# A hybrid RG-LRU and sparse-attention block on eight cores: the recurrence's work handed out anew among the engines

## The chip, the cores and the metric

The kernel runs on the eight cores of one Trainium2 chip. The cores exchange nothing: each computes 64 of the 512 rows of the output and all that these rows need. A time is the device time of the slowest core in microseconds. A profile is one execution, shown for its slowest core, here core 5. TensorE does the matmuls and transposes, ScalarE (ACT) activations, VectorE (DVE) elementwise work and reductions, GpSimd (POOL) a few masks and products, SyncE (SP) issues nearly all DMAs.

## The reference, cut to what matters

```python
mod = silu(c) @ w_ada + b_ada;  shift, scale, gate = split(mod, 3)
h = rms_norm(x, norm_g) * (1 + scale) + shift                     # 512 x 1024
x_lru, z_lru, q, k_cmp, v_cmp, k_slc, v_slc, k_win, v_win, gates, z_nsa = split(h @ w_in)

xc = causal_depthwise_conv(x_lru, conv_w, conv_b)                 # 4 taps, 512 channels
r, i = sigmoid(blockdiag(xc, w_a) + b_a), sigmoid(blockdiag(xc, w_x) + b_x)
a = exp(-8 * r * softplus(-lam))
h_lru = scan(h = a * h + sqrt(1 - a**2) * i * xc)                 # over the 512 positions
y_lru = rms_norm(h_lru, g_out_lru) * silu(z_lru)

kc, vc = the keys and values of blocks of 32 positions, each through a two-layer gelu network
o = g0 * attend(q, kc, vc) + g1 * attend(q, selected blocks) + g2 * attend(q, window)
y_nsa = rms_norm(o, g_out_nsa) * silu(z_nsa)                      # 8 heads of 64, ALiBi slopes
out = x + gate * (concat([y_lru, y_nsa]) @ w_out)
```

With 512 positions there are eight blocks of 64 and all of them are selected, so the selected and the window branch differ in their keys and values only.

## The kernel before, in words

Each core gets x rotated so that its own 64 rows stand last; `keep` is 1 from the slot on that holds position 0, and 0 ahead of it. Five programs, one for each engine, are written out by hand; an engine does its instructions in the order of its program and waits for semaphores that the others raise. Nothing is planned at run time.

**Start.** SP issues c, the constants, four tiles of x (`xt`), then the weights of the modulation (`ada_w`) and of the first product (`a_raw`). ScalarE computes a tanh of c, a square root on a dummy, which loads that function's table (L339), and then per tile of x the sum of squares and its root (L344, L346). VectorE inverts the root (`normalise`, L589) and scales tiles 0 to 2; ScalarE scales the last (L377). TensorE transposes x (`turn_x`), and VectorE computes the modulation columns (`modulate`, L604) for each of eight chunks k of 128 features.

**Loop over k.** In each of eight steps ScalarE makes the high part of the weights and of h, VectorE the low part, and TensorE does 18 matmuls (L919): high by high, low by high, high by low, for four banks of the recurrence's input (`B_X`) and two of the compressed branch. ScalarE also fills `lru_h` with the convolution's bias times `keep` (L374).

**Keys and recurrence.** ScalarE and VectorE split the key weights (L386, L664). VectorE then copies the four `B_X` banks to `lru_x`, masked (L670), and runs sixteen multiply-adds for the four taps (`conv`, L672). TensorE meanwhile does the key and value product of four tiles of tokens (`kv_high`, `kv_low`), with the gates' small matmuls in between (`gates_of`, L956), the queries (`q_project`), z (`z_project`) and the hidden layer of the compressed branch (`hidden`, L992). ScalarE evaluates the gates (`rg_act`, L397) and the decays (`decay`, L406), and empties the key tiles (`tile_out`, L389). VectorE multiplies the input gate in (L701), sums squares of keys and queries, takes their inverse roots by Newton steps (`rsqrt`, L529), writes `qn` (L748) and `kn` (L752), and makes the factor under the root (`lru_factor`, L732). The hidden layer's bank `B_HID` is the queries' bank `B_Q`, so `hidden(0)` waits for `qn_ready` (L996). ScalarE takes the square root of all four tiles at once between two table loads (L444 to L447), POOL multiplies by the input (L326), and VectorE scans (`lru_scan`, L798).

**Units.** Eight units (branch, pair, key head) follow: scores on TensorE, bias and maximum on VectorE (`add_bias`), exponential on ScalarE (`prob`), the factor on VectorE (`factor`; for unit 1 `factor_column`, L791, with the product on ScalarE), transposes back (`turn`), a copy (`pt_copy`) and the product with the values (`values`). The four scans, z, the gate columns (`gate_rows_of`, L711) and the compressed branch stand between them. The output projection and a short tail end the kernel.

Of the kernel before, what the change touches and what calls it, by code (L numbers as in the profile page):

```python
# [60 lines left out]
def build_program(nc):  # L61
# [20 lines left out]
    def sb(name, shape, at, dt=F32):  # L82
        return nc.alloc_sbuf_tensor_at(name, shape, dt, offset=at)
# [49 lines left out]
    pt = [sb("pt0", [P, KV, T, 256], r_a + 16384), sb("pt1", [P, KV, T, 256], r_t)]  # L133
# [152 lines left out]
    def pool_program(g):  # L286
# [35 lines left out]

        g.wait_ge(ix_ready, CT)
        g.wait_ge(sqrt_ready, 1)
        for ct in range(CT):
            gp.tensor_tensor(lru_c[:, ct, :], lru_c[:, ct, :], lru_h[:, ct, :], ALU.mult).then_inc(lru_in, 1)  # L326

    def act_program(act):
# [6 lines left out]
        sc.activation(lam_e[:], lam_abs[:], ACT.Exp, scale=-1.0).then_inc(lam_exp, 1)  # L335
        act.wait_ge(c_mm, 1)
# [5 lines left out]
        for t in range(T):  # L342
            act.wait_ge(x_in[t], 16)
            sc.activation(sq_out[t][:], xt[:, t, :], ACT.Square, accum_out=ss_x[:, t:t + 1]).then_inc(x_ss, 1)  # L344
            act.wait_ge(x_ss, t + 1)
            sc.activation(root[:, t:t + 1], ss_x[:, t:t + 1], ACT.Sqrt, scale=1.0 / D, bias=eps[:, 0:1]).then_inc(x_root, 1)  # L346
# [7 lines left out]
        def h_parts(k):  # L354
# [16 lines left out]
            if k < CT:  # L371

                act.wait_ge(masks_ready, 1)
                sc.activation(lru_h[:, k, :], keep[:], ACT.Copy, scale=cols_a[:, k, R_CB:R_CB + 1]).then_inc(cb_ready, 1)  # L374

        act.wait_ge(recips, T)
        sc.activation(xt[:, T - 1, :], xt[:, T - 1, :], ACT.Copy, scale=rs_x[:, T - 1:T]).then_inc(x_ready, 1)  # L377
# [5 lines left out]
        for n in range(2):  # L383
# [43 lines left out]
        tile_out(3)  # L427
        rg_act(3)
        decay(2)
# [54 lines left out]
        act.wait_ge(gp_mm, 2)  # L484
        sc.activation(gate_part[:, 0:512], bank(B_GP), ACT.Copy).then_inc(gp_out, 1)
# [3 lines left out]
        sc.activation(vc[:], ps[0:CW, B_CB, 320:320 + P].rearrange("p (k d) -> p k d", k=KV), ACT.Copy, scale=0.5).then_inc(vc_ready, 1)  # L489
        pt_copy(4)  # L490
# [28 lines left out]
    def dve_program(dve):  # L519
# [69 lines left out]
        def normalise(t):  # L589

            dve.wait_ge(x_root, t + 1)
            v.reciprocal(rs_x[:, t:t + 1], root[:, t:t + 1]).then_inc(recips, 1)
            if t == T - 1:
                return
# [36 lines left out]
        normalise(0)  # L631
# [3 lines left out]
        normalise(1)  # L635
        link(v.tensor_tensor(bias0[:], bias0[:], bias_tmp[:], ALU.add))
        normalise(2)
        link(v.tensor_tensor(bias_c[:], bias_c[:], slot_c[:], ALU.add))
        normalise(3)
# [22 lines left out]
        for n in range(2):  # L662
# [607 lines left out]
```

## Time and profile before

| | us |
|---|---|
| median of 3 runs | 134.88 (134.57 to 135.01) |
| the profiled execution's own time | 134.42 |
| its span, first to last instruction, core 5 | 132.3 |
| spans of the eight cores | 130.9 to 132.3 |
| TensorE, VectorE, ScalarE busy on core 5 | 116.0, 111.7, 86.3 |

The span lacks the 2.1 us of the execution that lie around the instructions. Busy times of engines overlap, so they don't add up to the span, and an idle time costs only where the engine is the one that the others wait for. In a timeline each row has its start, its length, the engine, the line of the program and the operation; what stands in brackets is how long the engine was idle before it and what ended that. A matmul's length includes its way through the array, so from one matmul's start to the next is less than the length.

### The profile page before, as it was taken

The page shows a single profiled execution, that of the slowest core. Times are in us where ns is not written, and L with a number is a line of the kernel's source. Part 1 is how long each engine was busy: PE and PEld are TensorE (multiplying, and loading weights), DVE is VectorE, ACT ScalarE, POOL GpSimd, SP SyncE. Part 2 cuts the span into 40 slices and gives each one's busy share as a digit, 9 for nine tenths or more (in the row PEclk, how much of TensorE's full clock was granted, in tenths as well). Part 3 has the DMA queues.
Part 4 walks back from the last instruction along what each step waited for, and adds up shares of the span by engine and source line. Part 5 has one row for each costly group of instructions (what it writes and reads, how often), then busy time and mean ns, then how long its engine had stood idle before and what let it go on. Part 6 is the DMA issues. An engine that isn't in the chain of part 4 may idle for free.

```text
span 132.3 us, 2058 instructions; the slowest of 8 cores (130.9 to 132.3 us)
## 1 busy us (share of the span) xinstructions
PE 116.0 (88%) x712; PEld 79.5 (60%) x712; DVE 111.7 (84%) x266; ACT 86.3 (65%) x162; POOL 9.1 (7%) x22
## 2 busy tenths in 40 slices
PE   2802179999999999999999999999999989999980
PEld 1201067878888887888885556566655647672650
DVE  3868599979899895489999999989987999995391
ACT  3298645866667437880113499988897889999400
POOL 6500000000000000000000000000009500000000
PEclk9999999999999999999999999999999999999997
DMA  2999999999999999999999973999999999950003
GB/s 32 193 305 276 352 354 323 332 328 338 332 325 342 344 331 308 335 287 340 374 332 315 381 255 87 320 275 315 297 317 337 339 302 243 336 218 2 0 0 82
DMA packets 7707, 36.06 MB, mean 273 GB/s; under 512 B 1041, under 2 KB 1425, under 8 KB 5394
## 3 DMA queue, kind: packets, MB, share of 16 engines
q1 hardware_dynamic: 7538, 35.81, 84.4%
q10 hardware_dynamic: 160, 0.13, 0.3%
q8 instruction: 5, 0.08, 0.2%
q14 instruction: 4, 0.03, 0.1%
HBM read 35.68 MB, written 0.26 MB: 272 GB/s over the span
## 4 chain that ended last, share of the span: by engine, by line
PE 68%; DVE 10%; DMA 8%; ACT 7%; issue 2%; SPq 2%; DVEq 0%; ACTq 0%
PE ps L919 26%; DMA xt<-x_rows 8%; PE ps L953 6%; PE ps L945 6%; PE ps L946 5%; PE ps L967 3%; PE ps L1066 3%; PE ps L976 3%; PE ps L987 3%; PE ps L1000 3%; PE ps L1101 3%; DVE sc_sb L780 2%; PE ps L904 2%; PE ps L1058 2%; DVE ada_w L604 2%
## 5 line engine op out<-in xcount | busy, mean ns | idle before, releaser
L919 PE MATMUL ps<-h_hl,a_hi 128*128 128x512 f32 x96 | 24.8, 406 | 0.3 <-ACT h_hl L360 0.3
L919 PEld LDWEIGHTS ps<-h_hl,a_hi 128*128 128x128 f32 x96 | 18.6, 196 | 5.0 <-ACT h_hl L360 1.2
L604 DVE CUSTOM_DVE_ANT_0 ada_w<-ada_w,c_b,cols_sb 128x1024 f32<-128x1024 f32 x16 | 20.5, 1280 | 0.6 <-DMA ada_w<-ada 0.4
L904 PE MATMUL ps<-ident,xt 128*128 128x128 f32 x32 | 6.6, 334 | 9.4 <-DVE xt L596 7.1
L352 ACT ACTIVATE a_hi<-a_raw 128x768 fp32r<-128x768 f32 x7 | 5.9, 848 | 11.0 <-DMA a_raw<-w_a 11.0
L919 PE MATMUL ps<-h_hl,a_lo 128*128 128x512 f32 x48 | 12.8, 401 | 0.0
L945 PE MATMUL ps<-kv_hi,h_hl 128*128 128x512 f32 x32 | 12.6, 393 | 0.0
L946 PE MATMUL ps<-kv_hi,h_hl 128*128 128x512 f32 x32 | 12.5, 390 | 0.0
L904 PEld LDWEIGHTS ps<-ident,xt 128*128 128x128 f32 x32 | 4.8, 168 | 12.5 <-issue 6.6
L326 POOL TENSOR_TENSOR lru_c<-lru_c,lru_h 128x512 f32<-128x512 f32 x4 | 5.2, 1326 | 93.4 <-ACT lru_c L446 93.4
L680 DVE SCALAR_TENSOR_TENSOR lru_h<-lru_x,cols_sb,lru_h 128x512 f32<-128x512 f32 x16 | 10.7, 745 | 0.0
L618 DVE TENSOR_TENSOR a_lo<-a_raw,a_hi 128x768 fp32r<-128x768 f32 x8 | 7.7, 958 | 2.4 <-ACT a_hi L352 2.4
L919 PEld LDWEIGHTS ps<-h_hl,a_lo 128*128 128x128 f32 x48 | 8.7, 189 | 1.7
L953 PE MATMUL ps<-kv_lo,h_hl 128*128 128x512 f32 x32 | 8.0, 397 | 0.0
L1101 PE MATMUL ps<-out_w,y 128*64 128x256 f32 (+1 forms) x48 | 7.4, 453 | 0.0
L1000 PE MATMUL ps<-w,cmp_x 128*62 128x256 f32 x64 | 7.3, 381 | 0.0
L953 PEld LDWEIGHTS ps<-kv_lo,h_hl 128*128 128x128 f32 x32 | 5.8, 188 | 2.4 <-issue 1.2
L945 PEld LDWEIGHTS ps<-kv_hi,h_hl 128*128 128x128 f32 x32 | 6.0, 188 | 2.1 <-issue 0.8
L360 ACT ACTIVATE h_hl<-ps,mod,s 128x512 fp32r<-128x512 f32 x7 | 5.4, 775 | 2.5 <-DVE mod L604 2.5
L401 ACT ACTIVATE lru_c<-ps,hb 128x512 f32<-128x512 f32 x4 | 2.7, 685 | 6.3 <-issue 4.1
L946 PEld LDWEIGHTS ps<-kv_hi,h_hl 128*128 128x128 f32 x32 | 6.0, 188 | 1.2
L394 ACT ACTIVATE k_sq<-ps 128x256 f32<-128x256 f32 x4 | 1.5, 385 | 7.5 <-PE ps L953 7.5
(216 smaller groups left out, 237.8 us busy)
## 6 DMA issues: line engine op xcount, KB each, us to landing
ada_w<-ada SPq DMA_DIRECT2D x16, 512.0 KB, 15.1
w<-w SPq DMA_DIRECT2D x2, 2048.0 KB, 32.9
out_w<-w_o SPq DMA_DIRECT2D x4, 1024.0 KB, 19.1
a_raw<-w_a SPq DMA_DIRECT2D x8, 384.0 KB, 15.8
q_w<-w_q SPq DMA_DIRECT2D x2, 1072.0 KB, 26.2
xt<-x_rows SPq DMA_DIRECT2D x4, 512.0 KB, 8.0
kv_raw<-w_kv SPq DMA_DIRECT2D x2, 1024.0 KB, 19.4
zn_w<-w_z SPq DMA_DIRECT2D x2, 1024.0 KB, 16.0
```

Of the source, the lines that this page charges most:

```text
L352: sc.activation(a_hi[k % A_HL][:], a_raw[k % A_RAW][:], ACT.Copy).then_inc(a_hi_ready, 1)
L360: sc.activation(h_hi[:, k, :], src, ACT.Identity, bias=mod[:, k, 0:1], scale=s1[:, k:k + 1]).then_inc(h_hi_ready, 1)
L604: v.tensor_tensor_reduce(out=r[:, part], in0=r[:, part], in1=c_b[:], scale=0.5, scalar=b_col[:, part, k:k + 1], op0=ALU.mult, op1=ALU.add, ...
L618: v.tensor_tensor(a_lo[k % A_HL][:], a_raw[k % A_RAW][:], a_hi[k % A_HL][:].bitcast(F32), ALU.subtract).then_inc(a_lo_ready, 1)
L680: v.scalar_tensor_tensor(out=lru_h[:, ct, :], in0=lru_x[:, ct, i:i + S], scalar=cols_a[:, ct, R_CW + i:R_CW + i + 1], in1=lru_h[:, ct, :], ...
L904: last = flip(dst[:, t * P:(t + 1) * P], xt[:, t, k * P:(k + 1) * P], ident[:])
L919: return mm(dst, w[k % A_HL][:, m * P:(m + 1) * P], h[:, k, :], start=start, stop=stop)
L945: mm(dst, h_lo[:, k, tok], kv_hi[k // 4][:, k % 4, :], start=(k == 0), stop=False)
L946: mm(dst, h_hi[:, k, tok], kv_hi[k // 4][:, k % 4, :], start=False, stop=False)
L953: last = mm(dst, h_hi[:, k, tok], kv_lo[k // 4][:, k % 4, :], start=False, stop=(k == KC - 1))
L1000: last = mm(ps[w * HD:w * HD + 2 * NCMP, B_HID, 0:HID], cmp_x[w][:, var, j8, KV * var:KV * (var + NCMP)], w1[w][:, j, :], start=(j == 0), ...
L1101: last = mm(ps[e * OWN:(e + 1) * OWN, dst, 0:count], y[:, c0 + ct, :], out_w[(c0 + ct) // 2][:, (c0 + ct) % 2, e * 512 + first:e * 512 + f ...
```

## The change

- The convolution's input is copied from the four banks by ScalarE (`lru_out`), unmasked, and ScalarE also computes the newest tap with the bias from the same bank (`newest_tap`). VectorE masks only three columns ahead of each block of 64 (`clear_edges`) and does three taps. POOL masks one column of the decay at each block's edge, and so what stands ahead of position 0 doesn't enter the scan behind it.
- TensorE's order: the gates come earlier, the low part of key tile 3 and the last gates ahead of the queries.
- ScalarE's square root of the decays, now in two halves with their own semaphore steps, moves ahead of the keys' copies; the scans move ahead of the units but for the last. `lru_factor(1)` now stands ahead of `qn`. The second pair of gate rows moves into and behind the units.
- POOL scales the biases in place of VectorE.
- ScalarE squares two tiles of x before it loads the table of the square root; one root serves both; ScalarE scales tiles 2 and 3.
- `gate_part` is copied behind the compressed keys, and their sum of squares on TensorE comes ahead of `values(0)`. The second buffer `pt1` has another place.

```diff
@@ pool_program
+        g.wait_ge(h_lo_ready, KC)
+        for e in range(2):
+            rows = slice(e * HD, e * HD + HD)
+            gp.tensor_scalar(bias0[rows, :], bias0[rows, :], 0.5 ** (e + 1), None, ALU.mult).then_inc(bias_ready, 1)
+            gp.tensor_scalar(bias_c[rows, :], bias_c[rows, :], 0.5 ** (e + 1), None, ALU.mult).then_inc(bias_ready, 1)
+        g.wait_ge(bias_ready, 4)
+        g.wait_ge(a_ready, 3 * CT)
+        later = lru_d[:, :, OWN:S].rearrange("p c (b s) -> p c b s", s=OWN)[:, :, :, 0]
+        kept = keep[:, OWN - 1:S - 1].rearrange("p (b s) -> p b s", s=OWN)[:, :, 0]
+        link(gp.tensor_tensor(later, later, kept.unsqueeze(1).broadcast_to([P, CT, S // OWN - 1]), ALU.mult))
         g.wait_ge(ix_ready, CT)
-        g.wait_ge(sqrt_ready, 1)
         for ct in range(CT):
+            g.wait_ge(sqrt_ready, ct // 2 + 1)
@@ act_program
+        square(0)
         act.wait_ge(c_mm, 1)
         sc.activation(c_b[:]..., ACT.Tanh, scale=0.5).then_inc(c_tanh, 1)
+        square(1)
         act.wait_ge(eps_ready, 1)
-        sc.activation(root[:, 4:5], eps[:], ACT.Sqrt)
-        for t in range(T): (square of tile t, root of tile t)
+        x_roots(0, 2)
+        square(2)
+        x_roots(2, 3)
+        square(3)
+        x_roots(3, 4)
...
-            if k < CT: (lru_h[:, k, :] = keep * bias)
...
+        x_scale(2)
+        x_scale(3)
         h_parts(0)
...
+        def lru_out(ct):
+            act.wait_ge(xl_done, ct + 1)
+            sc.activation(lru_x[:, ct, 3:S + 3], bank(B_X[ct]), ACT.Copy).then_inc(lru_x_ready, 1)
+        def newest_tap(ct):
+            act.wait_ge(xl_done, ct + 1)
+            sc.activation(lru_h[:, ct, :], bank(B_X[ct]), ACT.Identity, scale=cols_a[:, ct, R_CW + TAPS - 1:R_CW + TAPS],
+                          bias=cols_a[:, ct, R_CB:R_CB + 1]).then_inc(cb_ready, 1)
+        kv_half(0)
+        lru_out(0)
+        lru_out(1)
+        kv_half(1)
+        newest_tap(0)
+        newest_tap(1)
+        lru_out(2)
+        lru_out(3)
+        newest_tap(2)
+        newest_tap(3)
...
         rg_act(0)
+        decay(0)
         rg_act(1)
         tile_out(2)
-        decay(0)
         rg_act(2)
         decay(1)
+        rg_act(3)
+        tile_out(3)
+        decay(2)
         (queries squared, tanh of the gates)
-        tile_out(3)
-        rg_act(3)
-        decay(2)
         decay(3)
+        sc.activation(root[:, 5:6], eps[:], ACT.Sqrt)
+        for n in range(2):
+            act.wait_ge(one_less_a2, n + 1)
+            sc.activation(lru_c[:, 2 * n:2 * n + 2], lru_c[:, 2 * n:2 * n + 2], ACT.Sqrt, scale=0.25).then_inc(sqrt_ready, 1)
         z_copy(0)
+        sc.activation(root[:, 6:7], eps[:], ACT.Exp)
         (k_st, q_st)
-        (table load, square root of lru_c whole, table load)
@@ dve_program
+        def clear_edges(ct0):
+            dve.wait_ge(lru_x_ready, ct0 + 2)
+            edges = lru_x[:, ct0:ct0 + 2, OWN:S].rearrange("p c (b s) -> p c b s", s=OWN)[:, :, :, 0:3]
+            kept = keep[:, OWN - 3:S - 3].rearrange("p (b s) -> p b s", s=OWN)[:, :, 0:3]
+            link(v.tensor_tensor(edges, edges, kept.unsqueeze(1).broadcast_to([P, 2, S // OWN - 1, 3]), ALU.mult))
+        kv_low_part(0); clear_edges(0); kv_low_part(1); conv(0); clear_edges(2); conv(2)
+        key_sum(0); key_sum(1); (c_rep); input_gate(0); cmp_stack(0); gate_row(0, 0); input_gate(1)
+        gate_row(0, 1); cmp_stack(1); key_sum(2); input_gate(2); lru_factor(0); input_gate(3); key_sum(3)
         (queries' reduction, gates)
+        key_scales()
+        lru_factor(1)
         (qn, kn)
+        lru_scan(0)
+        lru_scan(1)
         (k_st, q_st)
+        lru_scan(2)
         add_bias(0)
         add_bias(1)
+        lru_scan(3)
         factor(0)
         factor_column(1)
...
         add_bias(7)
-        lru_scan(1)
+        gate_row(1, 0)
...
-        lru_scan(2)
-        lru_scan(3)
         (y of the recurrence)
+        gate_row(1, 1)
@@ pe_program
         kv_low(0)
         kv_low(1)
-        pe.wait_ge(lru_x_ready, 2)
+        gates_of(0)
         kv_high(2)
-        gates_of(0)
+        gates_of(1)
         kv_low(2)
-        kv_high(3, 0, 2)
-        gates_of(1)
-        kv_high(3, 2, KC)
+        kv_high(3, 0, 3)
         gates_of(2)
+        kv_high(3, 3, KC)
+        gates_of(3)
+        kv_low(3)
         q_project()
-        kv_low(3)
-        gates_of(3)
         z_project(0)
         hidden(0)
...
         turn(5)
-        values(0)
         (kc_ss)
+        values(0)
```

What stands in parentheses in the diff is told in words there.

## Rows read from the trace of the kernel before

**Rows 1.** The page, part 1: busy us, share of the span, instructions.
```profile
PE 116.0 (88%) x712; PEld 79.5 (60%) x712; DVE 111.7 (84%) x266; ACT 86.3 (65%) x162; POOL 9.1 (7%) x22
```
**Rows 2.** The chain of waits in order of time: start us, us, what.
```profile
95.62 1.28 ACT L444
...
97.12 1.80 ACT lru_c L446
...
98.94 1.28 ACT L447
```
**Rows 3.** Busy time by stretch: us, PE, PEld, DVE, ACT, POOL, clock, DMA, GB/s.
```profile
66.90:98.20 31.30, 31.30 (x219) 19.26 (x217) 30.09 (x70) 23.44 (x39) 0.00 (x0) 1.00 0.88 287
98.20:109.20 11.00, 10.52 (x90) 6.17 (x88) 9.76 (x27) 9.09 (x22) 5.19 (x4) 1.00 1.02 325
```
**Rows 4.** Timeline of TensorE, core 5, from the queries on.
```profile
79.49 3.83 PE L976 MATMUL ps<-q_w,h_own 128*64 128x268 f32 x32
83.26 2.11 PE L953 MATMUL ps<-kv_lo,h_hl 128*128 128x512 f32 x8
...
86.31 3.67 PE L987 MATMUL ps<-zn_w,h_own 128*64 128x256 f32 x32
89.82 3.62 PE L1000 MATMUL ps<-w,cmp_x 128*62 128x256 f32 x32
...
108.33 0.96 PE L1046 MATMUL ps<-k_st,q_st 64*128 64x512 f32 x6 [0.48 <-DVE negmax L780]
...
112.97 1.95 PE L1066 MATMUL ps<-pt,v_sb 128*64 128x256 f32 x16
```
**Rows 5.** Groups by line and shape: busy us, mean ns | idle before: the taps.
```profile
L680 DVE SCALAR_TENSOR_TENSOR lru_h<-lru_x,cols_sb,lru_h 128x512 f32<-128x512 f32 x16 | 10.7, 745 | 0.0
```
**Rows 6.** The tile bd: its DMA's issue, and us to its landing.
```profile
L251 SPq DMA_DIRECT2D bd<-w_rg x1: 3563/3563/3563, 37.1 to 37.1; - x1
...
DMA to landing us min/median/max: 28.4/28.4/28.4
```
**Rows 7.** Timeline of ScalarE: the squares of the queries.
```profile
84.77 0.36 ACT L425 ACTIVATE q_sqs<-ps 128x256 f32<-128x256 f32 x1
```
**Rows 8.** Timeline of VectorE from the queries' reduction on.
```profile
85.17 0.42 DVE L740 TENSOR_REDUCE ss_qk<-q_sqs 128x4 f32<-128x256 f32 x1
...
86.34 0.18 DVE L746 SCALAR_TENSOR_TENSOR ss_qk<-ss_qk,w_qk 128x20 f32<-128x20 f32 x1
...
88.89 0.42 DVE L748 TENSOR_TENSOR qn<-ps,rs_qk 128x256 f32<-128x256 f32 x1
...
93.50 1.23 DVE L736 SCALAR_TENSOR_TENSOR lru_c<-lru_c,lru_x 128x1024 f32<-128x1024 f32 x1 [0.16 <-ACT lru_c L412]
```
**Rows 9.** Timeline of TensorE on core 6: the first half of the hidden layer.
```profile
89.50 3.67 PE L1000 MATMUL ps<-w,cmp_x 128*62 128x256 f32 x32 [0.44 <-DVE qn L748]
```
**Rows 10.** Timeline of VectorE in the units: unit 1's column, and kc_st.
```profile
102.08 0.99 DVE L796 TENSOR_TENSOR fac<-fac,gates 128x1 f32<-128x1 f32 x1
...
113.56 0.24 DVE L825 SCALAR_TENSOR_TENSOR kc_st<-ps,gk,kc_st 128x32 fp32r<-128x32 f32 x1
```
**Rows 11.** Timeline of POOL: its four products.
```profile
99.10 5.19 POOL L326 TENSOR_TENSOR lru_c<-lru_c,lru_h 128x512 f32<-128x512 f32 x4 [93.42 <-ACT lru_c L446]
```
**Rows 12.** The tile xt, its first DMA alone: us to landing.
```profile
DMA to landing us min/median/max: 6.1/6.1/6.1
```
**Rows 13.** Timeline of ScalarE, core 5, at the start.
```profile
13.96 1.06 ACT L344 ACTIVATE sq_out<-xt 128x1024 f32<-128x1024 f32 x1 [1.13 <-DMA xt<-x_rows]
...
15.14 0.29 ACT L346 ACTIVATE root<-ss_x,eps 128x1 f32<-128x1 f32 x1
15.74 1.15 ACT L377 ACTIVATE xt<-xt,rs_x 128x1024 f32<-128x1024 f32 x1 [0.30 <-DVE rs_x L592]
```
**Rows 14.** Timeline of TensorE, core 5, at the start.
```profile
16.94 2.18 PE L904 MATMUL ps<-ident,xt 128*128 128x128 f32 x9 [2.30 <-ACT xt L377]
19.39 2.71 PE L919 MATMUL ps<-h_hl,a_hi 128*128 128x512 f32 x6 [0.26 <-ACT h_hl L360]
```

More of the change, by code:

```diff
@@ L335, in act_program, with square, x_roots, x_scale @@
         sc.activation(lam_e[:], lam_abs[:], ACT.Exp, scale=-1.0).then_inc(lam_exp, 1)
+        def square(t):
+            act.wait_ge(x_in[t], 16)
+            sc.activation(sq_out[t][:], xt[:, t, :], ACT.Square, accum_out=ss_x[:, t:t + 1]).then_inc(x_ss, 1)
+        def x_roots(t0, t1):
+            act.wait_ge(x_ss, t1)
+            sc.activation(root[:, t0:t1], ss_x[:, t0:t1], ACT.Sqrt, scale=1.0 / D, bias=eps[:, 0:1]).then_inc(x_root, t1 - t0)
+        def x_scale(t):
+            act.wait_ge(recips, t + 1)
+            sc.activation(xt[:, t, :], xt[:, t, :], ACT.Copy, scale=rs_x[:, t:t + 1]).then_inc(x_ready, 1)
+        square(0)
         act.wait_ge(c_mm, 1)
         sc.activation(c_b[:].rearrange("p (b n) -> p b n", b=2), ps[:, B_C[0]:B_C[0] + 2, :], ACT.Tanh, scale=0.5).then_inc(c_tanh, 1)
+        square(1)
         act.wait_ge(eps_ready, 1)
-        sc.activation(root[:, 4:5], eps[:], ACT.Sqrt)
[L342 to L346, printed above, removed]
+        x_roots(0, 2)
[3 more added lines that the diff above has]
+        x_roots(3, 4)
         def a_high(k):
@@ L381, in act_program, with kv_half @@
             h_parts(k)
-        for n in range(2):
+        def kv_half(n):
             act.wait_ge(kv_in[n], 16)
@@ L589, in normalise @@
         def normalise(t):
[L591 removed]
+            dve.wait_ge(x_root, max(t + 1, 2))
             v.reciprocal(rs_x[:, t:t + 1], root[:, t:t + 1]).then_inc(recips, 1)
[L593 removed]
+            if t >= 2:
                 return
@@ L634, in dve_program @@
         link(v.tensor_scalar(bias_tmp[:], keep[:], -1.0, -MASKED, ALU.add, ALU.mult))
-        normalise(1)
         link(v.tensor_tensor(bias0[:], bias0[:], bias_tmp[:], ALU.add))
-        normalise(2)
         link(v.tensor_tensor(bias_c[:], bias_c[:], slot_c[:], ALU.add))
-        normalise(3)
+        for t in range(T):
+            normalise(t)
         modulate(0, 1)
@@ L661, in dve_program @@
                 v.tensor_scalar(c_silu[:], c_silu[:], 0.5, None, ALU.mult).then_inc(c_ready, 1)
-        for n in range(2):
+        for m, r in enumerate((R_BA, R_BX)):
+            v.tensor_scalar(hb[:, m, :], cols_a[:, :, r], 0.5, None, ALU.mult).then_inc(cols_ready, 1)
+        v.tensor_scalar(gl_half[:], cols_a[:, :, R_GL], 0.5, None, ALU.mult).then_inc(cols_ready, 1)
+        v.tensor_scalar(gn_half[:], cols_a[:, :, R_GN], 0.5, None, ALU.mult).then_inc(cols_ready, 1)
+        for b, r in enumerate((Q_GS, Q_GW, Q_GC)):
+            v.scalar_tensor_tensor(out=gk[:, b:b + 1], in0=cols_b[:, Q_GQ:Q_GQ + 1], scalar=SCALE * (0.5 if b == 2 else 1.0),
+                                   in1=cols_b[:, r:r + 1], op0=ALU.mult, op1=ALU.mult).then_inc(cols_ready, 1)
@@ L737, in lru_factor, with key_scales, lru_scan @@
                                    op1=ALU.mult).then_inc(one_less_a2, 1)
+        def key_scales():
+            dve.wait_ge(k_sum, T + 1)
+            dve.wait_ge(slopes_ready, 9)
+            link(v.scalar_tensor_tensor(out=ss_qk[:], in0=ss_qk[:], scalar=HD * EPS, in1=w_qk[:], op0=ALU.add, op1=ALU.mult))
+            rsqrt(rs_qk[:], ss_qk[:], nt[:])
+        def lru_scan(ct):
+            dve.wait_ge(lru_in, ct + 1)
+            v.tensor_tensor_scan(lru_h[:, ct, :], lru_d[:, ct, :], lru_c[:, ct, :], 0.0, ALU.mult, ALU.add).then_inc(lru_h_ready, 1)
+        key_sum(0)
+        key_sum(1)
+        dve.wait_ge(c_ready, 1)
+        v.tensor_copy(c_rep[:], c_silu[:].unsqueeze(2).broadcast_to([P, KC, 32])).then_inc(rep_ready, 1)
+        input_gate(0)
+        cmp_stack(0)
+        gate_row(0, 0)
+        input_gate(1)
+        gate_row(0, 1)
+        cmp_stack(1)
+        key_sum(2)
+        input_gate(2)
+        lru_factor(0)
+        input_gate(3)
+        key_sum(3)
         dve.wait_ge(q_sqd, 1)
@@ L753, in dve_program @@
                             rs_qk[:, 4 * t:4 * t + 4].unsqueeze(2).broadcast_to([P, 4, HD]), ALU.mult).then_inc(kn_ready, 1)
-        input_gate(3)
-        lru_factor(0)
-        for e in range(2):
-            rows = slice(e * HD, e * HD + HD)
-            v.tensor_scalar(bias0[rows, :], bias0[rows, :], 0.5 ** (e + 1), None, ALU.mult).then_inc(bias_ready, 1)
-            v.tensor_scalar(bias_c[rows, :], bias_c[rows, :], 0.5 ** (e + 1), None, ALU.mult).then_inc(bias_ready, 1)
-        lru_factor(1)
+        lru_scan(0)
+        lru_scan(1)
         for b in range(2):
```

78 lines of the change are left out of this document (20 added, 58 removed).

## The prediction, on record before the changed kernel ran

> **What bounds the kernel now.** I read the busy times first, then the chain of waits, then the busy time by stretch, then the timelines of TensorE, VectorE and ScalarE around the edits. TensorE is busy for 116.0 of 132.3 us [rows 1]. The chain of waits runs over matmuls up to 93.4 us, leaves TensorE for ScalarE, where two table loads and the square root of the decays lie one behind the other, about 4.8 us [rows 2], and comes back to TensorE at 108.3 us. That invites the thought that the recurrence bounds the middle of the kernel. The busy time by stretch contradicts it: between 66.9 and 98.2 us TensorE has 31.30 us of work in 31.30 us, and between 98.2 and 109.2 us it lacks 0.48 us only [rows 3], which is one wait, of the scores at 108.33 us for a bias [rows 4]. So behind 19.4 us the order of TensorE's own work sets the time. No matmul goes or comes with this change. What it can win there is the 0.48 us and a few tenths; what it can lose is any wait that it puts in front of a matmul. I therefore walked TensorE's new order against the moments at which its operands would be there.
>
> **Convolution and masks.** Four masked copies and four of the sixteen taps (10.7 us in all, so 0.67 each [rows 5]) leave VectorE; ScalarE gets eight passes of that size and loses the four bias fills in the loop over k, where it waits for weights anyway. By my walk the last tap of the first pair ends near 64.5 us and that of the second near 69 us, where all sixteen ended at 73.4 us. TensorE asks for the first pair at 66.9 us, since the first gates now come right behind the low part of tile 1. Its weights, issued at 37.1 us, land 28.4 us later, at 65.5 us [rows 6], 1.4 us ahead. Cost nothing, gain nothing: TensorE had waited for none of it. If this cover fails it costs the lateness itself, 0 to 1.5 us. ScalarE's second half of the key weights slips about 1 us behind two copies of PSUM and is still 3 us early. POOL's scaling of the biases and its small mask product lie in time in which POOL has nothing else.
>
> **Queries behind the key tile.** Before, TensorE does the query projection (start 79.49 us), the low part of tile 3, the gates of block 3 and only then the projection of z (86.31 us) and the first half of the hidden layer (89.82 us) [rows 4]. After, the low part and the gates come first: the queries start where 3.77 us (83.26 less 79.49) are left ahead of z, at 86.31 - 3.77 = 82.54 us, and are complete 3.83 us later, at 86.37. TensorE wants the hidden layer, whose bank is that of the queries and which waits for `qn_ready`, still at 89.82 us. It leaves 3.45 us for the chain from the finished queries to `qn`, which used to have 6.5.
>
> That chain, step by step: ScalarE squares the queries, 0.36 us [rows 7], with 0.05 us on either side, so VectorE reduces from 86.82. The reduction (0.42) and the gates' small operation (one like that of L746, 0.18) take about 0.53 us with their overlap, the scales and Newton steps 2.55 us (from 86.34 to 88.89) [rows 8]. Now `lru_factor(1)` stands ahead of `qn`, 1.15 us from start to start (busy 1.23) [rows 8]; its input, the last decay, is done near 89.1, before VectorE reaches it. `qn` itself takes 0.42. Sum: 86.82 + 0.53 + 2.55 + 1.15 + 0.42 = 91.47 us, against 89.82: a wait of **1.65 us** on TensorE, in every core, since nothing behind it can pass. That this wait can be real one sees on core 6, where TensorE stood 0.44 us for `qn` at this very place even in the old order [rows 9]. Bounds: 0.5 us, if the factor were free, and 2.3 us, if ScalarE's fourth tile copy or third decay delays the squares by 0.6.
>
> **Recurrence ahead of the units.** The stretch of ScalarE from [rows 2] moves to about 89 to 94 us and lies under the hidden layer. The scans, 1.2 us each in the groups by line, leave the units' stream except the last, which now stands between the second bias and the first factor. The units start 1.65 us late, with hidden(1) behind hidden(0). In them VectorE gives back the 0.48 us wait, since `factor_column` took 0.99 us for one column [rows 10] while POOL was in its four products of 1.3 us [rows 11]; those are over before the units now, and 0.8 us saved pays for the last scan ahead of the first factor. I take -0.48; bounds -0.6 and +0.3 (the scan uncovered).
>
> **Compressed keys.** `kc_ss` moves ahead of `values(0)`, which starts at 112.97 us [rows 4]; it needs `kc_st`, which VectorE starts at 113.56 us and ends at 113.80 [rows 10]. Before, 1.9 us of values covered that. By shifts: TensorE arrives at 112.97 + 1.65 - 0.48 = 114.14; VectorE, whose second scan is replaced by a gate row of equal length, at about 113.80 + 0.6 = 114.4. I take **+0.35** with what surrounds it; bounds 0 and 0.9. What follows stays in TensorE's shadow: two scans less make the left half of y early, but TensorE reaches it in its own order.
>
> **Start.** The squares now wait for x ahead of the sigmoid of c. On core 5 the first x tile lands 6.1 us after 1.54, at 7.64 us [rows 12]. Then two squares with their reads (1.15 each: the last one started at 13.96 and its root at 15.14 [rows 13]), the tanh (as many elements as a square, so about 1.0), the table load (1.3), a root (0.2), a square, a root and a square: the last root starts near 15.0 us, where it started at 15.14. No gain: the table load used to lie in the time before x was squared. Then ScalarE scales two tiles, not one, at 1.15 us each; the last is ready 0.66 us later, and nine transposes of 2.18 us [rows 14] end near 19.8 us, where the first product started at 19.39. That product's six matmuls run at 0.42 us each, half the later pace, so part of the loss lies in slow time, and two short waits later in the loop absorb some more. I take **+0.35**; bounds -0.4 (x lands 1.5 us earlier) and +1.5 (every early matmul slow for longer).
>
> **Sum**, against the profiled execution's own 134.42 us (span 132.3, 2.1 around it): 134.42 + 1.65 - 0.48 + 0.35 + 0.35 = 136.29. The median of the three runs, 134.88, is 0.46 above that execution; the same runs that give it would give up to 136.75. I name 136.4 us.
>
> **Rivals.**
> *A, the forecast*, 0.50: 136.4, own range 135.8 to 137.2.
> *B, a small loss*, 0.20: the start costs nothing, `kc_ss` doesn't wait and the units give back more than the 0.48, to about -0.8: 134.42 + 1.65 - 0.8 = 135.3, with the median 135.5. For it: VectorE has two scans less behind 113.8 us. Against: TensorE has no other gap to close.
> *C, the shared port*, 0.15: POOL's four products now lie beside the scans. An operation of one column with two SBUF inputs took 0.99 us beside them, where `qn`, of 256 columns, took 0.42 [rows 8, 10]: it seems to have waited for the end of a product. The scans have two SBUF inputs too. If each of the first two waits for one product of 1.3 us, k_st is late for the first scores by about 1.2 us: 137.6. The Trainium skill says in its GPSIMD Engine Reference, section "Key points", that GpSimd shares its SBUF interfaces with VectorE and that they contend where a VectorE instruction has two SBUF inputs; the long one-column row agrees. By that rule alone the time would be C's, without it A's.
> *D, not slower*, 0.15: the chain of waits is right about 93 to 108 us, and the recurrence taken from ScalarE there opens the units, while `qn` comes in time. Place: TensorE's wait at hidden(0). It decides at 0.5 us: below that the 0.48 pays for it, above it can't. It needs the chain of 5.1 us to fit in 3.45. Time: 134.42 - 0.48, by the median 133.9 to 134.9, centre 134.3. For it speaks only the chain; against it every row of the walk.
>
> **How the numbers follow.** A difference of 0.3% (0.4 us) is what can be told from none. B and A lie above 135.3 almost wholly; D gives faster 0.10 and same 0.05; B adds 0.05 to the same. Faster 0.10, same 0.10, slower 0.80. Range 135.2 to 137.8: it leaves out most of D and little above C.
>
> **What would show it.** In the changed profile: TensorE idle before the first hidden matmul, released by VectorE's `qn`, 1.2 to 2 us; the idle before the fourth scores gone; a short idle before `kc_ss`; the first product at 19.6 to 20.3 us; `factor_column` near 0.2 us; scans at 1.2 us (A) or above 2 (C). No idle before hidden(0) would make the prediction wrong, as would a first product ahead of 19 us on the slowest core.

## The result

The changed kernel takes 136.03 us (median of 5 runs, 135.47 to 136.32), the kernel before 134.71 in the same job (134.41 to 135.01): 1.009 times as long, 95% interval 1.006 to 1.012. Predicted were 136.4 us, with a range of 135.2 to 137.8.

Part 1 of the page of after, in the columns of [rows 1] (busy us, share of the span, instructions):

```profile
PE 116.8 (87%) x712; PEld 80.7 (60%) x712; DVE 107.0 (80%) x255; ACT 89.0 (66%) x166; POOL 16.3 (12%) x27
```

VectorE lost 4.7 us of work and POOL won 7.2, as intended, and TensorE has the same 712 matmuls. The end came later all the same. The reason stands in TensorE's timeline on core 0 (start us, us, engine, line; in brackets the idle before it and what ended it), which answers to [rows 4]:

```profile
82.96 3.83 PE L1016 MATMUL ps<-q_w,h_own 128*64 128x268 f32 x32
86.63 3.62 PE L1027 MATMUL ps<-zn_w,h_own 128*64 128x256 f32 x32
92.19 3.67 PE L1040 MATMUL ps<-w,cmp_x 128*62 128x256 f32 x32 [1.94 <-DVE qn L799]
...
100.63 0.96 PE L1085 MATMUL ps<-k_st,q_st 64*128 64x512 f32 x6
...
110.11 0.98 PE L1085 MATMUL ps<-k_st,q_st 64*128 64x512 f32 x6
...
115.18 0.41 PE L1183 MATMUL ps<-kc_m,ones 64*128 64x32 f32 x4 [0.34 <-issue]
```

L1016 is the query projection, L1027 z, L1040 the first half of the hidden layer: it stood 1.94 us for `qn`. The fourth scores (110.11) no longer wait, and the four matmuls of `kc_ss` (115.18) do. The chain of waits of the same core (start us, us, what) shows how `qn` got on the path, and that `lru_factor(1)`, line 764, is on it too, between the last Newton step and `qn`:

```profile
86.84 0.40 ACT q_sqs L465
87.26 0.43 DVE ss_qk L794
87.80 0.19 DVE ss_qk L771
...
90.14 0.19 DVE rs_qk L572
90.36 1.23 DVE lru_c L764
91.62 0.44 DVE qn L799
92.19 3.67 PE ps L1040 x32
```

The two table loads and the root that stood in the chain of before [rows 2] have left it: they now run beside the hidden layer. Nothing was won by that: before, TensorE had work while they ran.

**One measure for all runs.** The time is that of the slowest of eight cores. In many executions of the runs below, in every one of e1, some cores ran with a lower granted clock, so stretches and mean spans are compared on cores at full clock, and times are given for e9, e10 and e11 alone. On such a core the matmuls behind the first `kv_high` follow each other so rigidly that a stretch agrees within 0.03 us between cores wherever the waits in it are the same. From the timelines of TensorE (differences of start times; the last row of stretches runs to the end of the last matmul), in us:

```
stretch from .. to       before after   e1    e2    e5    e6    e9    e10   e11
core read                  1      1     0     7     2     1     1     0     3
kv_high(0)..hidden(0)    33.90  36.10 34.84 34.16 36.09 36.09 34.16 34.84 33.90
hidden(0)..scores(0)      8.40   8.44  8.63 13.79  8.45  8.94  8.40  8.44  8.40
scores(0)..z transposes  11.01  10.39 10.39 12.17 10.40 10.40 12.13 10.54 10.44
z transposes..out left    9.58   9.99  9.98  9.99  9.57  9.98  9.57  9.58 10.12
out left..last matmul     9.79   9.78  9.79  9.78  9.79  9.79  9.79  9.78  9.79
sum                      72.68  74.70 73.63 79.89 74.30 75.20 74.05 73.18 72.65
mean span of a core     131.70 133.50 132.70 139.14 133.44 134.59 133.00 132.32 132.34
its standard error        0.05   0.09  0.12  0.14  0.20  0.34  0.07  0.08  0.08
```

The last two rows take the cores at full clock of every execution, 10 to 178 per kernel; e2's cores fall to a mean clock of 0.97 to 0.98, nearly all of it in and behind the wait that is shown below. A ± is one standard error. e1 to e4 ran on one chip (before has 131.66 ± 0.08 there), e5 to e10 on a second (131.70) and e11 on a third (132.28 ± 0.05); on which chip after's 133.50 was taken is not on record, and a difference between chips is in none of the errors.

After less before is 74.70 - 72.68 = +2.02 us behind the start, and +1.80 ± 0.10 in the span. The column of before is that of a core without a wait up to hidden(0). Two of its eight cores had one, so that their sums are 73.01 (core 3) and 73.32 (core 6, that of [rows 9]), and the mean of the eight is 72.79; in after all eight wait alike, 1.92 to 1.94 us, and have 74.69 to 74.73.

Two stretches of core 1, up to hidden(0) and on to the fourth scores, in the columns of [rows 3], first before, then after:

```profile
55.00:88.90 33.90, 33.90 (x195) 22.98 (x195) 32.13 (x75) 20.05 (x34) 0.00 (x0) 1.00 0.92 309
88.90:108.30 19.40, 18.91 (x165) 11.55 (x161) 17.98 (x42) 16.54 (x33) 5.20 (x4) 1.00 1.00 319
```

```profile
54.20:90.30 36.10, 34.17 (x194) 22.89 (x192) 30.03 (x63) 29.68 (x49) 1.84 (x3) 1.00 0.87 300
90.30:109.10 18.80, 18.80 (x162) 12.02 (x162) 17.24 (x37) 11.37 (x27) 6.62 (x4) 1.00 1.00 322
```

In the first, 1.93 us of the added 2.20 are idle time; TensorE's busy time is longer too, by 0.27. In the second the idle 0.49 is gone.

### The profile page after: what moved, and what is told of

Same layout as the page of the kernel before. It is cut to its first block, busy times and chain, and to the rows that moved or that the text cites. A ratio compares the mean times of both kernels' runs of the same rounds, so it can differ in the third digit from the quotient of the medians.

```text
span 134.5 us, 2056 instructions; the slowest of 8 cores (132.6 to 134.5 us)
## 1 busy us (share of the span) xinstructions
PE 116.8 (87%) x712; PEld 80.7 (60%) x712; DVE 107.0 (80%) x255; ACT 89.0 (66%) x166; POOL 16.3 (12%) x27
## 4 chain that ended last, share of the span: by engine, by line
PE 77%; DVE 6%; ACT 6%; DMA 5%; issue 1%; SPq 1%; DVEq 0%; ACTq 0%
PE ps L959 26%; PE ps L993 6%; PE ps L985 6%; PE ps L986 5%; PE ps L1040 5%; DMA xt<-x_rows 5%; PE ps L944 3%; PE ps L1097 3%; PE ps L1007 3%; PE ps L1105 3%; PE ps L1016 3%; PE ps L1027 3%; PE ps L1085 3%; PE ps L1140 3%; ACT sq_out L349 2%; ACT xt L357 2%
## 5 line engine op out<-in xcount | busy, mean ns | idle before, releaser
L959 PE MATMUL ps<-h_hl,a_lo 128*128 128x512 f32 x48 | 13.4, 418 | 0.0
L959 PEld LDWEIGHTS ps<-h_hl,a_lo 128*128 128x128 f32 x48 | 9.3, 202 | 1.9
L1040 PE MATMUL ps<-w,cmp_x 128*62 128x256 f32 x64 | 7.3, 382 | 1.9 <-DVE qn L799 1.9
L326 POOL TENSOR_SCALAR bias<-bias 64x512 f32<-64x512 f32 x2 | 3.1, 1528 | 45.6 <-DVE h_hl L659 45.5
L488 ACT ACTIVATE sc_sb<-sc_sb,negmax 128x512 f32<-128x512 f32 x8 | 5.7, 714 | 4.4 <-DVE negmax L825 4.4
L723 DVE SCALAR_TENSOR_TENSOR lru_h<-lru_x,cols_sb,lru_h 128x512 f32<-128x512 f32 x12 | 8.1, 746 | 0.0
L985 PEld LDWEIGHTS ps<-kv_hi,h_hl 128*128 128x128 f32 x32 | 6.0, 188 | 2.8 <-issue 1.6
L707 DVE TENSOR_TENSOR kv_lo<-kv_raw,kv_hi 128x2048 fp32r<-128x2048 f32 x2 | 4.6, 2291 | 3.7 <-ACT kv_hi L404 3.7
L1040 PEld LDWEIGHTS ps<-w,cmp_x 128*62 128x62 f32 x64 | 4.8, 135 | 4.2 <-issue 2.5
L337 POOL TENSOR_TENSOR lru_c<-lru_c,lru_h 128x512 f32<-128x512 f32 x4 | 6.8, 1737 | 2.2 <-ACT lru_c L476 2.2
```

The source lines that it names most:

```text
L723: v.scalar_tensor_tensor(out=lru_h[:, ct, :], in0=lru_x[:, ct, i:i + S], scalar=cols_a[:, ct, R_CW + i:R_CW + i + 1], in1=lru_h[:, ct, :], ...
L959: return mm(dst, w[k % A_HL][:, m * P:(m + 1) * P], h[:, k, :], start=start, stop=stop)
L985: mm(dst, h_lo[:, k, tok], kv_hi[k // 4][:, k % 4, :], start=(k == 0), stop=False)
L1040: last = mm(ps[w * HD:w * HD + 2 * NCMP, B_HID, 0:HID], cmp_x[w][:, var, j8, KV * var:KV * (var + NCMP)], w1[w][:, j, :], start=(j == 0), ...
```

## The experiments

**e1: the factor behind `qn`.** In the kernel after:

```diff
         key_scales()
-        lru_factor(1)
         v.tensor_tensor(qn[:] ...).then_inc(qn_ready, 1)
+        lru_factor(1)
```

> The changed kernel with one line moved: lru_factor(1) stands behind qn, not ahead of it. My theory, that TensorE's wait before the hidden layer is the loss: qn comes 1.23 us earlier, the wait falls from 1.94 us to about 0.7, and the time falls by 1.2 us, from 136.0 to about 134.8, level with the kernel before. Rival, the units set the pace, so that the wait is covered: the first scores come 1.2 us earlier but the end moves by less than 0.4 us, 135.7 or more. Rival, the loss is at the start: no change, 136.0.

Measured: the mean span is 132.70, 0.80 below after; the wait at hidden(0) is 0.67 us, 1.27 less. Its TensorE, core 0:

```profile
89.67 3.67 PE L1040 MATMUL ps<-w,cmp_x 128*62 128x256 f32 x32 [0.67 <-DVE qn L798]
93.27 1.09 PE L1066 MATMUL ps<-ident,kn 128*128 128x128 f32 x8
94.20 0.38 PE L1070 MATMUL ps<-ident,qn 128*128 128x128 f32 x2
94.51 3.67 PE L1040 MATMUL ps<-w,cmp_x 128*62 128x256 f32 x32
98.30 0.96 PE L1085 MATMUL ps<-k_st,q_st 64*128 64x512 f32 x6
```

So one instruction of the recurrence ahead of `qn` carries two thirds of the wait. Only 1.07 us came back (table: 74.70 to 73.63), as hidden(0) to scores(0) grew from 8.44 to 8.63: k_st and q_st, behind two scans, are now late by 0.2 us (in e10, where these scans stand behind them, it is 8.44 again).

**e2: queries ahead again, scans where they were.** In the kernel after, on every engine the order of before around the queries; the scans still ahead of k_st. TensorE's part of the edit:

```diff
         kv_high(3, 3, KC)
-        gates_of(3)
-        kv_low(3)
         q_project()
+        kv_low(3)
+        gates_of(3)
```

> The changed kernel with the order of before around the queries on all engines: the query projection ahead of the low part of key tile 3 and of the last gates, and the squares of the queries, input_gate(3) and lru_factor(1) where they stood. My theory: no wait before the hidden layer, so 1.94 us less than the changed kernel, 134.1 us, 0.6 below the kernel before, since the 0.48 us wait of the fourth scores stays gone. Rival, the recurrence is now late: its square roots move back between the keys' copies and the first unit, the scans come late, and the first scores or the third bias wait for 1 to 2 us: 135 to 136 us.

Measured: the wait at hidden(0) is gone, yet the mean span is 139.14, 5.6 above after. My expectation of a gain fell, and the rival was far too small. VectorE and then TensorE of core 7, which kept its full clock up to here:

```profile
92.50 1.22 DVE L764 SCALAR_TENSOR_TENSOR lru_c<-lru_c,lru_x 128x1024 f32<-128x1024 f32 x1 [2.25 <-ACT lru_c L450]
96.41 4.42 DVE L776 TENSOR_TENSOR_SCAN lru_h<-lru_d,lru_c 128x512 f32<-128x512 f32 x2 [2.69 <-POOL lru_c L337]
100.75 1.38 DVE L809 SCALAR_TENSOR_TENSOR k_st<-ps,gk,k_st 128x512 fp32r<-128x512 f32 x2
...
102.61 1.65 PE L1085 MATMUL ps<-k_st,q_st 64*128 64x512 f32 x6 [5.32 <-DVE q_st L812]
104.18 3.04 PE L1027 MATMUL ps<-zl_w,h_own 128*64 128x256 f32 x16
```

With the queries early, the gates of block 3 are late, so the last decay, the roots, POOL's products and the two scans are late; and the scans stand ahead of k_st in VectorE's order. The first scores waited 5.32 us for them. This says why the changed kernel has its queries late: with the scans ahead of k_st and q_st the last gates must come early, and a wait at `qn` is the price, 0.67 us of it by e1. Early queries with the scans behind k_st and q_st, but ahead of the units, were not run. The stretch behind the wait shows TensorE's pace, with the granted clock in the third column from the right:

```profile
102.60:104.20 1.60, 1.59 (x8) 0.88 (x8) 0.99 (x1) 0.00 (x0) 0.00 (x0) 0.50 1.02 338
104.20:107.20 3.00, 3.00 (x20) 1.59 (x18) 2.87 (x7) 1.52 (x4) 0.00 (x0) 0.63 0.97 324
107.20:112.00 4.80, 4.80 (x42) 2.98 (x44) 3.40 (x13) 4.06 (x10) 0.00 (x0) 1.00 1.02 265
```

**e3 and e4: the start by itself.** e3 is the kernel before with the new start, e4 the kernel after with the old one. The edit on ScalarE, from old to new (on VectorE `normalise` changes with it: it waits for the first two roots together and scales tiles 0 and 1 only):

```diff
-        sc.activation(root[:, 4:5], eps[:], ACT.Sqrt)
-        for t in range(T):
-            act.wait_ge(x_in[t], 16)
...
+        square(0)
...
+        square(1)
...
+        x_roots(0, 2)
+        square(2)
+        x_roots(2, 3)
+        square(3)
+        x_roots(3, 4)
...
+        x_scale(2)
+        x_scale(3)
```

> The kernel before with the changed start alone: x squared ahead of the table load, one root for two tiles, tiles 2 and 3 scaled by ScalarE. My theory, of the prediction: 0.35 us slower, 135.1, as the last transposes come 0.66 us later. Rival, from the traces: the root of the last tile now comes as x lands, by core 13.2 to 14.8 us against 13.9 to 15.1, and that pays for the second scaling: within 0.2 us, 134.7. Rival, the start gains: 134.2.

> The changed kernel with the start of before. If the changed start costs 0.35 us: 135.7. If it costs nothing: 136.0. If it gains 0.5 us, which would square the median's loss of 1.3 us with the 1.8 us that the waits behind it make: 136.5.

Measured: before with the new start 131.89 ± 0.11, where before has 131.66 ± 0.08 in that job, so +0.23 ± 0.14; after with the old start 133.57 ± 0.13, where after has 133.50 ± 0.09 in another job, so the new start is worth -0.07 ± 0.16 there. The two don't agree on a sign. At two standard errors the first allows -0.05 to +0.5 us and the second, which also compares two jobs, -0.4 to +0.25: no cost of the start is shown, and neither is it shown that 0.35 is wrong.

**e5: `kc_ss` behind `values(0)` again.** In the kernel after:

```diff
-        last.then_inc(kc_ss, 1)
-        values(0)
+        last.then_inc(kc_ss, 1)
...
         turn(5)
+        values(0)
         pe.wait_ge(kc_sq, 1)
```

> The kernel after, with one thing undone: values(0) stands ahead of the four matmuls of kc_ss again, as before. In after those four start 0.34 us late on every core (idle behind the sixth turn, waiting for kc_st, which VectorE ends at 115.07). Theory: this idle is worth its full length, because TensorE carries the end: the mean span of an undisturbed core falls from 133.5 to 133.15, and the idle ahead of kc_ss is gone. Rival: kc_ss starts 1.6 us later by it, its root on ScalarE comes later, and the compressed scores, which need the root's reciprocal, are then late: span unchanged or up by as much as 0.5 us, with an idle at the first out_project or the c_s transposes.

Measured: the idle is gone, and on core 2 the stretch behind the z transposes is 9.57 instead of 9.99 us, the sum 74.30 instead of 74.70. Its TensorE there:

```profile
112.67 1.09 PE L1097 MATMUL ps<-ident,sc_sb 128*128 128x128 f32 x8
113.69 1.95 PE L1105 MATMUL ps<-pt,v_sb 128*64 128x256 f32 x16
115.57 0.41 PE L1184 MATMUL ps<-kc_m,ones 64*128 64x32 f32 x4
115.91 1.09 PE L1097 MATMUL ps<-ident,sc_sb 128*128 128x128 f32 x8
```

Cores 3, 6 and 7, also at full clock, give 74.29, 74.29 and 74.31. The span alone (133.44 ± 0.20 from 18 cores) could not have told this from nothing. The rival's late root did not show.

**e6: no scan beside a product.** In the kernel after:

```diff
-            dve.wait_ge(lru_in, ct + 1)
+            dve.wait_ge(lru_in, CT)
```

> The kernel after, with every scan made to wait until GpSimd has done all four of its products. If the scans took 2.21 us instead of 1.21, and the products 1.7 instead of 1.3, because the two ran side by side, then here the four products take 5.2 us in all and the first two scans 1.21 each. If the length comes from something else (the engine's state, the two scans in a row), they stay at 2.21. End: the products end about 97 on core 0, and scans 0 and 1 then run to 99.5, ahead of k_st and q_st, which so end near 101.2 where TensorE needs them at 100.63: span up by 0.5 to 1 us. Rival: nothing lost, as the scores wait for ScalarE's half of k_st anyway.

POOL's products and the scans, first after (core 0), then e6 (core 7):

```profile
91.99 6.82 POOL L337 TENSOR_TENSOR lru_c<-lru_c,lru_h 128x512 f32<-128x512 f32 x4 [2.17 <-ACT lru_c L476]
...
93.30 4.42 DVE L776 TENSOR_TENSOR_SCAN lru_h<-lru_d,lru_c 128x512 f32<-128x512 f32 x2
97.65 1.38 DVE L809 SCALAR_TENSOR_TENSOR k_st<-ps,gk,k_st 128x512 fp32r<-128x512 f32 x2
```

```profile
90.93 4.98 POOL L337 TENSOR_TENSOR lru_c<-lru_c,lru_h 128x512 f32<-128x512 f32 x4 [2.17 <-ACT lru_c L476]
...
95.94 2.34 DVE L776 TENSOR_TENSOR_SCAN lru_h<-lru_d,lru_c 128x512 f32<-128x512 f32 x2 [3.65 <-POOL lru_c L337]
```

Apart, two scans take 2.34 us and four products 4.98; side by side 4.42 and 6.82. The slowing is mutual, and it goes when the two no longer lie side by side, the only thing that the edit changed. The first scores were 0.5 us late (8.94 for 8.44), within what was expected. In after the slow scans ended at 97.72, and q_st at 99.36, still 1.3 us ahead of the scores at 100.63: there the contention is real and costs nothing.

**e9: the moves taken back, the rest kept.** The edits of convolution, masks, bias scaling and early gate rows stay; queries and roots in the order of before, `lru_factor` 0 and 1 behind kn, start and `kc_ss` as before. The scans:

```diff
-        lru_scan(0)
-        lru_scan(1)
...
         add_bias(1)
-        lru_scan(3)
+        lru_scan(0)
...
         add_bias(7)
-        gate_row(1, 0)
+        lru_scan(1)
...
+        lru_scan(2)
+        lru_scan(3)
         dve.wait_ge(z_ready, 2)
```

> What is left of the change when its moves are taken back: ScalarE's input and newest tap, the masks at block edges, the bias scaling on GpSimd and the early gate rows stay as in after; the queries are ahead of kv_low(3) and gates(3) again, on every engine, ScalarE's roots stand behind its half of q_st again, both lru_factors behind kn, the start is that of before, values(0) ahead of kc_ss; the scans stand behind add_bias(1), behind add_bias(7) and the last two ahead of y (before: the first one behind add_bias(3)). Theory: the loss of after came from the moves alone, and the only useful part was the fourth scores' wait: no wait at hidden(0) or at the scores, mean span of an undisturbed core 131.66 - 0.48 = 131.2, time 0.3 to 0.4 % below before, 134.3. Rival: the convolution on ScalarE and the products on GpSimd cost something by themselves (ScalarE later into the tanhs of tile 3): 131.7 or above, with a wait at the k sums or at hidden(0). Second rival, from the queries' run: moving the queries ahead is itself what cost 5.6 us: 137 or above.

Measured: 135.68 us, 1.007 times before (1.0045 to 1.010), mean span 133.00. Both of my readings missed. hidden(0) and the scores wait for nothing, as the theory said; but scores(0) to the z transposes takes 12.13 us where before had 11.01. POOL and VectorE, core 0:

```profile
98.14 6.51 POOL L337 TENSOR_TENSOR lru_c<-lru_c,lru_h 128x512 f32<-128x512 f32 x4 [3.37 <-ACT lru_c L471]
...
100.35 1.82 DVE L767 TENSOR_TENSOR_SCAN lru_h<-lru_d,lru_c 128x512 f32<-128x512 f32 x1
102.09 0.13 DVE L822 RECIPROCAL fac<-den 128x1 f32<-128x1 f32 x1
102.26 1.27 DVE L823 TENSOR_SCALAR sc_sb<-sc_sb,fac,gates 128x512 f32<-128x512 f32 x1
103.45 0.15 DVE L830 RECIPROCAL fac<-den 128x1 f32<-128x1 f32 x1
103.63 1.04 DVE L831 TENSOR_TENSOR fac<-fac,gates 128x1 f32<-128x1 f32 x1
```

But for the two reciprocals everything of VectorE between 100.35 and 104.6 is slow: the scan 1.82 for 1.21, `factor(0)` 1.27 for 0.55, the column 1.04 for 0.16 in after (in before, beside the products too, 0.99). From the start of `add_bias(1)` to that of the next bias VectorE takes 4.85 us here and 2.66 in after, with the same instructions between them; the three lengths explain it (0.61 + 0.72 + 0.88 = 2.2). ScalarE's copy and `gl_sq` wait for the column, and the second turn for them. The list of waits of TensorE (us in total, times, longest) on core 0 has it, and the timelines of all eight cores have the same 1.44 or 1.45 us:

```profile
PE ps L1088 <- ACT gl_q L491: 1.4, 1, 1.4
```

This is the mechanism of rival C of the prediction, its price paid, in a place where VectorE stands on TensorE's path. The place is neither kernel's: before has its first scan behind `add_bias(3)`, so e9 does not price the edits that it kept, apart from the 34.16 up to hidden(0). It also shows what the early order of the change is good for: it takes POOL's products out of the units.

**e10: late queries, but nothing of the recurrence ahead of what TensorE waits for.** In the kernel after, the edits of e1 and e5, and

```diff
-        lru_scan(0)
-        lru_scan(1)
         for b in range(2):
...
                         ALU.subtract).then_inc(q_ready, 1)
+        lru_scan(0)
+        lru_scan(1)
         lru_scan(2)
```

> The kernel after with the late queries kept, but lru_factor(1) behind qn, all of the first three scans behind k_st and q_st, and values(0) ahead of kc_ss. With lru_factor(1) behind qn alone an undisturbed core took 132.70, with 0.67 us of wait at hidden(0) and 0.19 at the first scores (for q_st). Theory: the 0.19 goes, since k_st and q_st no longer stand behind two scans, and the 0.34 of kc_ss goes: 132.2. Rival: the scans, now starting at about 95.9, end at about 99.5 or, side by side with the products, 101, later than the first scores (99.2), so that add_bias(0) comes late and with it the first turn: 132.7 or above, with an idle at turn(0).

Measured: 135.06 us against 134.78, ratio of the means 1.0004 (0.9969 to 1.004); mean span 132.32 (expected 132.2), +0.62 over before. VectorE, core 0:

```profile
94.58 1.41 DVE L807 SCALAR_TENSOR_TENSOR k_st<-ps,gk,k_st 128x512 fp32r<-128x512 f32 x2 [2.71 <-ACT k_st L481]
95.91 0.41 DVE L810 TENSOR_TENSOR q_st<-ps,q_st 128x256 fp32r<-128x256 f32 x1
96.24 3.44 DVE L776 TENSOR_TENSOR_SCAN lru_h<-lru_d,lru_c 128x512 f32<-128x512 f32 x3
99.61 0.66 DVE L825 CUSTOM_DVE_ANT_0 sc_sb<-ps,bias 128x512 f32<-128x512 f32 x1
```

POOL's products are over at 95.6 here, so the three scans take 1.15 each, and TensorE waits behind the start only the 0.67 us for `qn`. Four lines moved give back three quarters of the loss behind the start (1.52 of 2.02 us), and by the times this version can't be told from before. What is left, 73.18 - 72.68 = 0.50 us, is +0.94 up to hidden(0), +0.04 behind it and -0.47 in the units.

**e11: one scan later, in the kernel before.** If the fourth scores' wait was the only idle time that all cores of before have, it could be had with one line:

```diff
-        lru_scan(0)
         factor(2)
...
         v.scalar_tensor_tensor(out=gl_h[:], ...).then_inc(gl_ready, 1)
+        lru_scan(0)
         factor(4)
```

> The kernel before with a single instruction moved: the first scan stands behind the second gelu product (gl_h) instead of behind the first (gl_q), so that it is no longer ahead of factor(2), factor(3) and the two biases on which the fourth scores wait. In before these scores waited 0.49 us. Theory: the wait goes and nothing takes its place, since turn(4) has 2 us of other TensorE work ahead of it and turn(6) half a us of slack: the stretch from the first kv_high to the end falls from 72.68 to 72.2 us, the mean span of an undisturbed core from 131.70 to 131.2, the time by 0.3 to 0.4 %. Rival: factor(4) to add_bias(7) come 1.2 us later by it, add_bias(7) then ends at 111.0 and factor(7) and kc_st at 113.5 on core 0, behind kc_ss's place at 113.0: the wait only moves there, span unchanged within 0.1.

Measured: 135.77 us against 135.24, ratio of the means 1.0037 (1.0005 to 1.007), mean spans 132.34 ± 0.08 against 132.28 ± 0.05. The wait went (11.01 to 10.44 us) and came back behind it (9.58 to 10.12); the sum is 72.65 against 72.68 on core 3. (Up to hidden(0), which the edit doesn't touch, only cores 3 and 4 have 33.90; the other six take 0.2 to 0.85 us more, two of them with 0.53 us of idle for `qn`.) The rival was right in what it foresaw, at another place than it said: `kc_ss` waits for nothing, and TensorE waits for the root of the compressed keys, which ScalarE starts 1.40 us behind the start of `kc_ss`, behind its copies (`pt_copy`) and a table load, where before has 0.73 (cores 3 and 1). On core 0:

```profile
117.05 0.84 PE L1155 MATMUL ps<-kc_st,q_st 64*128 64x32 f32 x12 [0.31 <-ACT kc_r L494]
```

So moving this scan within the units does not win the 0.49 us. In the changed kernel three of the four scans leave the units, and there the gap stays closed. No version that I ran beats the kernel before.

## Why the prediction was right, and where it was not

The direction, its mechanism and its place held: TensorE's own order sets the time, and the first half of the hidden layer stood for `qn` on all eight cores. But the sum came out closer than its terms. The wait and what the units give back were both taken too small, the gates' new places were missing, and the term of the start was not borne out, nor was its first product where the prediction put it. That these errors offset each other is luck.

**The wait for `qn`: 1.65 predicted, 1.94 measured.** From the start of the queries TensorE arrived after 7.29 us (90.25 - 82.96; predicted 7.28), and `qn` let it go after 9.23 (predicted 8.93). The reduction came when it was expected (4.30 us after the queries' start, predicted 4.28), the scales and Newton steps took 2.56 (2.55). The 0.3 us too little is 0.11 in the factor (90.36 to 91.62: 1.26 for 1.15; the row in [rows 8] has a length of 1.23 and doesn't show the 1.15, which is near the 1.13 from `lru_factor(0)` to its follower in before, an instruction of another kind) and 0.15 from the end of `qn` to the first matmul, which my sum did not have. e1 confirms the link: without the factor 0.67 us.

**The units: -0.48 predicted, -0.62 measured** (11.01 to 10.39). The wait of 0.49 is gone. `factor_column` took 0.16 us on core 0, for 0.99 in [rows 10], as its reason went with POOL's products. But e11 shows that the column was not needed for this: there it still takes 0.98, only the scan behind `gl_q` is gone, and the fourth scores no longer wait. What the prediction made of the shorter column, room for a scan, is not refuted by it; in e11 the wait came back further behind, in after it didn't.

**Compressed keys: +0.35 predicted, +0.41 measured** (9.58 to 9.99; e5 takes it away, 9.57). kc_st ended at 115.07, TensorE had arrived at 114.84.

**Start: +0.35 predicted, +0.23 ± 0.14 (e3) and -0.07 ± 0.16 (e4) measured.** This step is not borne out, and a sign that the prediction had named as one of being wrong came true: on core 0, the slowest, the first product came at 18.91, where 19.6 to 20.3 was forecast and a product ahead of 19 us would speak against it. Two things made the difference. The first square started at 6.97, when its x had landed, for 7.64 in the walk; the last root came at 14.35, for 15.0, the copies ran from 14.55 and the nine transposes from 16.78 to 18.96. And the product followed them at once. In before it had come 0.26 to 0.90 us behind the transposes on all eight cores, waiting for `h_hl` ([rows 14] shows it for core 5); in after only core 3 has such a wait, 0.31. I had charged the delay of the copies and not looked for the wait that covers a part of it. On the mean of the eight cores the first product came at 18.63 us, for 18.43 in before.

**The gates' new places: 0 predicted, +0.25 measured.** Up to hidden(0) both kernels have the same matmuls; e9, with the queries early again, still has 34.16 where before has 33.90, and of TensorE's new order e9 keeps only the earlier places of gates 0 to 2. TensorE is busy for it, not idle. By the timelines of core 1 the low part of tiles 0 and 1 takes 3.72 us for 3.62 up to the start of what follows it, now the first gates, and the high part of tile 2 behind these gates 3.86 for 3.72; the rest of the order adds 0.01. In that high part the first wide matmul starts 0.33 us ahead of the second, where these start every 0.23, and a few of the next ones 0.01 later. Why a change between the two kinds of matmul costs this was not isolated.

**Convolution, masks, bias scaling: 0 predicted.** No wait of TensorE on a tap, on `bd` or on a mask appears in any run. VectorE's taps ended at 64.5 and 68.7 us on core 0 (walked: 64.5 and 69), and the first gates started at 67.06.

**The sum.** 1.94 - 0.62 + 0.41 + 0.25 + 0.04 = +2.02 behind the start, against a core of before without a wait; the prediction had 1.65 - 0.48 + 0.35 = 1.52 there and 0.35 ahead of it, 1.87 in all. On the mean of the eight cores, two of which waited in before too, it is 74.70 - 72.79 = 1.91. That agrees with +1.80 ± 0.10 in the mean span and with e4, the kernel after with the old start: 133.57 - 131.66 = +1.91 ± 0.16 in one job. The median rose by 1.32 only. The median time, that of the slowest core, stood 3.0 us above the mean span in before (134.71 - 131.70, the span from a later job), 2.5 in after (136.03 - 133.50). That before's waits fall on some cores only, while after's falls on all, would narrow this gap, and so could a difference between chips; neither was tested, and the cause stays open.

**The rivals.** B has half its conditions: the start may cost nothing, but `kc_ss` waits and the units give back 0.6, not 0.8. C's mechanism is there (scans of 2.2 us) and its consequence is not: I had made k_st late by 1.2 us without asking how early it is. It was 1.3 us ahead of need. The Trainium skill's GPSIMD Engine Reference, "Key points", says that GpSimd shares its SBUF interfaces with VectorE and that they contend where a VectorE instruction has two SBUF inputs or runs in a 2-port mode. For the scans, with two SBUF inputs, e6 agrees (2.34 us apart, 4.42 together). In e9 `factor(0)`, a tensor_scalar with one large input and two columns, took 1.27 for 0.55 as well; which of the two conditions it met no run shows. D needed a wait under 0.5 us; the shortest with late queries was 0.67 (e1, e10).

## What to carry to other kernels

Where one engine is busy without a gap, a change to the others can win only the gaps that it has, here 0.49 us on every core, and should be judged by walking that engine's new order and asking at each matmul for the chain that frees it. Of an instruction put ahead of a released value, its whole length counts once the chain is late: `lru_factor(1)` ahead of `qn` was two thirds of the new wait. And work that contends should be read with its slack: the slow scans of after cost nothing beside the hidden layer, while in e9 a scan, a factor and a column slowed in the units made TensorE wait 1.4 us.

## What the runs showed of the hardware

- VectorE and POOL slow each other, both ways: scans 1.2 to 2.2 us, four products 4.98 to 6.82 us, a tensor_scalar over 512 columns 0.55 to 1.27, an operation on one column 0.16 to 1.04.
- POOL's scaling of a 64 x 32 tile took 0.28 us once and 1.84 us the second time in the same execution of after; a VectorE operation on 128 x 2048 (line 707, 54.21 to 56.50) ran beside the second; no run takes it away:

```profile
52.88 0.28 POOL L327 TENSOR_SCALAR bias_c<-bias_c 64x32 f32<-64x32 f32 x1
...
54.81 1.84 POOL L327 TENSOR_SCALAR bias_c<-bias_c 64x32 f32<-64x32 f32 x1
```

- TensorE's granted clock stayed 1.00 over the idle 1.94 us of after, and was 0.50, its 1.2 GHz level, in the 1.6 us behind the idle 5.32 us of e2; so the six matmuls of the first scores took 1.65 us for 0.96, and the sixteen behind them 3.04 for 1.95. That is 1.8 us on top of the 5.3.
